# Products of ones at TensorE's stage edges, a reordered output unit and packed row weights in a two-block network

## The diff under test

Extra products whose results are never read (a helper `keep_clock`: the matrix of ones times constants, 128x128 by 128x256) are put on TensorE's queue at the start, at both layers' ends, ahead of the attention stage's first unit, ahead of the router, on both sides of the router's running sums, and before and within the last norm's sums. The first ones, at the start, multiply a chunk of zeros that VectorE sets. The pool half of the fourth output unit moves behind the sums of the head norm. The load of ScalarE's table for the last norm moves ahead of the norm's first square. The row weights are packed to 96 columns, and the first load of the kernel takes only that part (384 KB in place of 1 MB).

```diff
-                sp.dma_start(ring[:, n, :], stream[n]).then_inc(landed[n], 16)
+                part = KC * 96 if n == 0 else UNIT
+                sp.dma_start(ring[:, n, 0:part], stream[n][:, 0:part]).then_inc(landed[n], 16)
...
                 if kind == "rows":
+                    w = slot[:, 0:KC * 96].rearrange("p (k m) -> p k m", k=KC)
...
+            def keep_clock(place, n, width=S):
+                for _ in range(n):
+                    pe.matmul(place, ones, con[:, 0:width], start=True, stop=True, skip_group_check=True)
...
                 elif kind == "norm":
+                    if not lay and not k:
+                        pe.wait_ge(eps_set, 1)
+                        for _ in range(9):
+                            pe.matmul(A[3][:, 0:S], arena[:, Z, 0:P], arena[:, Z, :], start=True, stop=True, skip_group_check=True)
                     for j in range(4 if k or not lay else 0):
                         norm_sum(lay, 4 * k, j)
+                    if not lay and not k:
+                        keep_clock(A[3][:, 0:S], 6)
                 elif kind == "next_sum":
+                    if k == 3:
+                        pe.wait_ge(ple_cp.sem, ple_cp.at(lay, 1))
+                        keep_clock(A[3][:, 0:S], 9)
                     norm_sum(lay + 1, 0, k)
+                    if k == 3:
+                        keep_clock(A[3][:, 0:S], 6)
...
             def norm2(n, pieces=range(4)):
                 for j in pieces:
+                    if n == 4:
+                        keep_clock(G[0][:, 0:S], 2)
                     norm_sum(DEPTH, 4 * (n - 1), j)
...
             ada_cols2(0)
+            keep_clock(A[2][:, 0:S], 8)
             win(0)
...
             values(3)
-            out_products(3, pool, True, False)
             pe.wait_ge(o2_sq, 1)
             pe.wait_ge(sc_exp, 16)
             for hd in range(HEADS2):
                 mm = pe.matmul(A[2 + hd // 2][:, hd % 2 * S:hd % 2 * S + S], ones, arena[:, SQ + hd, :], start=True, stop=True)
             mm.then_inc(o2_ss, 1)
+            out_products(3, pool, True, False)
             pe.wait_ge(o2_fin, 1)
...
             norm2(3, (2, 3))
+            keep_clock(A[2][:, 0:S], 10)
...
+            keep_clock(G[0][:, 0:S], 12)
             pe.wait_ge(r_mem, 1)
...
             mm.then_inc(r_cum, 1)
+            keep_clock(G[0][:, 0:S], 8)
...
+            pe.wait_ge(y2_fin, 1)
+            keep_clock(G[0][:, 0:S], 3)
             norm2(4)
...
# ScalarE
             def norm2(n):
+                if n == 4:
+                    prime()
...
-                    if n > 2 and j == 2:
+                    if n == 3 and j == 2:
                         prime()
...
# VectorE
+            st.done(V.memset(arena[:, Z, :], 0.0))
+            st.wait()
             V.memset(eps[:], EPS).then_inc(eps_set, 1)
...
# host
-    parts = [units(rows)] + [...]
+    packed = np.zeros((1, P, UNIT), np.float32)
+    packed[0, :, :KC * 96] = rows[:, :96].reshape(KC, P, 96).transpose(1, 0, 2).reshape(P, KC * 96)
+    parts = [packed] + [...]
```

More of the change, by code:

```diff
@@ L2739, in layer_units @@
     g = seg["gates"]
-    parts = [units(rows)] + [(units_by_token if k in ("hi", "mv") else units)(seg[k])
+    packed = np.zeros((1, P, UNIT), np.float32)
+    packed[0, :, :KC * 96] = rows[:, :96].reshape(KC, P, 96).transpose(1, 0, 2).reshape(P, KC * 96)
+    parts = [packed] + [(units_by_token if k in ("hi", "mv") else units)(seg[k])
                              for k in ("z", "xbc", "hf", "hq", "hi", "hg", "mq", "mk", "mv", "mo")]
```

## The program it belongs to

```python
# first block, twice
u = rmsnorm(h); parts = split(u @ w_in)            # its small "row" part: dt, i, f (80 columns)
h = h + merged(ssd, hgrn2, mlstm) @ w_out          # three branches of the parts
h = h + gated_conv_ffn(rmsnorm(h))
h = h + (p[l] @ w_ple) * sigmoid(h @ w_ple_gate)
x = rmsnorm(h)
# second block, once
mod = silu(c) @ w_ada + b_ada                      # sh1, sc1, g1, sh2, sc2, g2
z = (rmsnorm(x) * (1 + sc1) + sh1) @ w_in          # q, k, v, pool input
a = rms_norm_per_head(diff_attention(q, k, v))     # four heads
x = x + g1 * (concat([a, multiscale_pool(z)]) @ w_out)
h = rmsnorm(x) * (1 + sc2) + sh2
y = moe(h)                                         # router: 4 groups, 8 experts each, 2 chosen
out = rmsnorm(x + g2 * y)
```

## Baseline

| | before |
|---|---|
| time, median of 3 runs | 2213.29 us (2212.36 to 2214.88) |
| the profiled execution's own time | 2216.68 us |
| its span | 2214.6 us |
| PE busy | 2024.0 us (91%) |
| DVE busy | 1202.5 us (54%) |
| ACT busy | 877.9 us (40%) |
| the chain that ended last, by engine | PE 70%, DMA 14%, DVE 6%, ACT 5%, SPq 3%, issue 2% |
| DMA in the span's last quarter | 422 GB/s in slices 33 to 39 of 40, 285 in the last |

### Its profile

The page is one execution under the profiler, slowest core; times in us unless marked ns, Lnnn a source line. Parts: engine busy times, 40 slices in busy tenths (PEclk is TensorE's granted clock), DMA queues, the critical chain, the costliest instruction groups (busy, mean ns, idle before and its releaser), DMA issues.

```text
span 2214.6 us, 47710 instructions
## 1 busy us (share of the span) xinstructions
PE 2024.0 (91%) x20606; PEld 1723.1 (78%) x20606; DVE 1202.5 (54%) x2113; ACT 877.9 (40%) x1057; POOL 30.8 (1%) x61
## 2 busy tenths in 40 slices
PE   8999999999999999999999999999999767767666
PEld 7998858889999989988588989999887544433333
DVE  5887756388677557887662796875333200000001
ACT  5555533464565455546343555654412200000001
POOL 0000000000000000000000000000000000000000
PEclk9999999999999999999999999999999898888888
DMA  6465333444455545553434444555574799999996
GB/s 239 177 215 179 126 142 134 159 159 177 172 180 190 209 153 176 207 190 133 153 116 161 162 172 172 181 181 197 205 305 161 300 421 422 422 422 422 422 421 285
DMA packets 71496, 499.45 MB, mean 226 GB/s; under 512 B 8384, under 2 KB 8512, under 8 KB 12848
## 3 DMA queue, kind: packets, MB, share of 16 engines
q1 hardware_dynamic: 66384, 481.41, 56.9%
q0 software_dynamic: 4384, 14.75, 2.0%
q10 hardware_dynamic: 576, 1.05, 0.1%
HBM read 496.03 MB, written 1.15 MB: 224 GB/s over the span
## 4 chain that ended last, share of the span: by engine, by line
PE 70%; DMA 14%; DVE 6%; ACT 5%; SPq 3%; issue 2%; DVEq 0%; ACTq 0%
PE bank L875 25%; PE bank L880 12%; DMA ring<-stream 10%; PE bank L885 9%; DMA arena<-stream 4%; SPq L726 3%; PE bank L1117 3%; PE bank L818 2%; PE bank L830 2%; PE bank L863 2%; PE bank L911 2%; PE bank L1372 1%; PE bank L1220 1%; PE bank L868 1%; PE bank L1093 1%
## 5 line engine op out<-in xcount | busy, mean ns | idle before, releaser
L885 PE MATMUL bank<-u,ring 128*128 128x256 f32 x1152 | 256.1, 381 | 0.0
L2317 DVE TENSOR_TENSOR ring_r<-ring,weights_and_u_split 128x2048 fp32r<-128x2048 f32 x88 | 201.6, 2291 | 91.2 <-ACT weights_and_u_split L1739 87.4
L885 PEld LDWEIGHTS bank<-u,ring 128*128 128x128 f32 x1152 | 216.9, 190 | 30.2 <-issue 0.8
L2651 DVE COPY arena<-bank 128x128 f32<-128x128 f32 x32 | 9.3, 291 | 401.7 <-PE bank L1390 401.7
L880 PE MATMUL bank<-weights_and_u_split,ring_r 128*128 128x256 f32 x1592 | 208.9, 283 | 0.0
L875 PE MATMUL bank<-weights_and_u_split,hidden_and_weights_high 128*128 128x256 f32 x1600 | 202.2, 284 | 0.3 <-ACT hidden_and_weights_high L1739 0.3
L1739 ACT ACTIVATE weights_and_u_split<-ring 128x2048 fp32r<-128x2048 f32 x88 | 167.9, 1909 | 82.3 <-PE bank L880 45.0
L875 PEld LDWEIGHTS bank<-weights_and_u_split,hidden_and_weights_high 128*128 128x128 f32 x1600 | 195.4, 192 | 5.2 <-issue 4.3
L880 PEld LDWEIGHTS bank<-weights_and_u_split,ring_r 128*128 128x128 f32 x1592 | 199.0, 192 | 0.0
L2317 DVE TENSOR_TENSOR ring_r<-ring,hidden_and_weights_high 128x2048 fp32r<-128x2048 f32 x60 | 137.0, 2286 | 33.9 <-ACT hidden_and_weights_high L1739 33.9
L1372 PE MATMUL bank<-ring,arena 128*32 128x256 f32 x1008 | 90.1, 488 | 59.5 <-DMA ring<-stream 59.5
(11 more groups left out here) (396 smaller groups left out, 3462.4 us busy)
## 6 DMA issues: line engine op xcount, KB each, us to landing
ring<-stream SPq DMA_DIRECT2D x329, 1024.0 KB, 4.9
arena<-stream SPq DMA_DIRECT2D x128, 1024.0 KB, 26.3
arena<-rows_scratch POOLq DMA_DIRECT2D x48, 256.0 KB, 3.8
h<-x_d ACTq DMA_DIRECT2D x4, 256.0 KB, 5.2
out<-arena SPq DMA_DIRECT2D x2, 512.0 KB, 2.6
con<-con_d SPq DMA_DIRECT2D x1, 976.5 KB, 13.8
arena<-con_d POOLq DMA_DIRECT2D x1, 848.0 KB, 7.2
par<-par_d POOLq DMA_DIRECT2D x2, 422.0 KB, 4.6
```

Of the source, the lines that this page charges most:

```text
L885: mm = pe.matmul(bank[:, c * S:(c + 1) * S], w[:, k, c * P:(c + 1) * P], x[:, k, :], start=(k == 0), stop=(k == KC - 1))
L2317: tt(ring_r[:, POS[k] % RING, :], w, high(k).bitcast(F32), ALU.subtract).then_inc(wlo_ok.sem, 1)
```

## A guess before measuring

TensorE was taken to bound the kernel up to the router, and the experts' weights from there, at some 421 GB/s. The terms summed to 7.8 us saved, for a forecast of 2205.5 us, range 2199.5 to 2211.

## Timing with the edit

About level: a run takes 0.41% more time than it did.

The changed kernel takes 2224.2 us (median of 6 runs, 2222.77 to 2225.34) against 2215.02 us for the kernel before in the same session: a ratio of 1.0041, with a 95% interval of 1.0028 to 1.0054. It is slower by some 9 us. The profiled spans differ by 7.5 us, 2222.1 against 2214.6.

What follows compares the result with a forecast made beforehand.

Steps and rivals of the forecast that it cites:

- The price of a product: Sixteen 128x256 products were taken to cost 3.62 us at the full clock and 6.5 us behind the stage edges.
- The first layer's end: At the second layer's start, fillers fit waits of about 1.9 and 1.7 us; row unit 6.49 to about 3.7: 2.8 saved.
- The edge to the second block: At this edge, 1 us saved by the same means as at the second layer's start: fillers in the waits.
- The head norm and the output units: Pool half fills the 3.73 us wait: sums 1.1 us earlier, 48 products 10.9 in place of 12.31 us; 2.5 together.
- The router: Twelve and eight fillers fit waits of 3.30 and 2.36 us; gathering products could lose 1.5 us; 1 us counted as saved.
- The start: Nine zero products end behind 8.5 us, sums could have begun at 5.93; faster sums only repay that: 0.5 us lost.
- The last norm: At the kernel's end, the earlier table load and the fillers give perhaps 1 us.
- That a lead reaches the end through the experts' stream: Experts begin with full slots and idle queues, so any lead TensorE gains earlier starts their stream sooner and reaches the end.
- The way in which it would end slower: Fillers run at half clock: last norm's 27 products 11 us, router overruns 2.5, start loses 1.3; near 2219 us, chance 0.06 slower.

## Afterwards

### Why the prediction was wrong

The main cause of the measured loss is the time of the extra products on TensorE at three places. At the start and at the second layer's end (with the attention's first unit) they overran the waits that they were to fill; in the last norm they stood behind the wait. The changed trace lost 2.7, 4.1 and 3.8 us there. With the products taken out at these places alone the kernel took 2212.46 us, 0.9985 of the kernel before; the whole change took 1.0041 of it.

The forecast was 2205.5 us, 7.8 us saved. Point by point:

- *The price of a product.* It was read as "sixteen 128x256 products" in 3.62 us, so twelve and eight "take 2.7 and 1.8 us". The row's count is of records, and a float32 product leaves two: those sixteen are eight products, as the code of the norm says (four pieces of two). The twelve took 5.63 us and the eight 3.72, in waits of 3.30 and 2.36 us. This is the step that failed: a product costs 0.45 us at the full clock and 0.8 at half of it, twice what the forecast counted. The overruns at the start, at both layers' ends and around the router follow from it. This step does not account for the whole gap to the forecast: with every count of extra products about halved, which is near what the forecast's price would have filled, the kernel took 2214.33 us, 0.9992 of the kernel before (0.9982 to 1.0001). The loss was gone, the 7.8 us were not won.
- *The first layer's end, 2.8 us to be saved.* The row unit did fall, from 6.49 to 3.62 us. But nine products took 4.05 us in a wait of 1.94 and six 2.75 in one of 1.69, so the edge won only 0.5 us. With four and three products the same edge won 2.8 us in the trace, the forecast's number: mechanism right, fill mis-sized.
- *The edge to the second block (the second layer's end to the attention's first unit), 1 us to be saved.* It lost 4.1. The nine products held the last sums until 1591.06 us, though their squares ended at 1589.23. The six behind the sums stand ahead of the modulation products on TensorE's queue; ScalarE copies those before it squares for the next norm. So their 2.75 us on TensorE held up a square two engines on: from the last sums to the next norm's it took 7.03 us in place of 6.13. The eight before the first unit took 3.72 us in a wait that had been 2.10. With half of the products this edge won 0.3 us; without any it won 1.5, as the products there ran at the full clock.
- *The head norm and the output units, 2.5 us to be saved.* Right, and somewhat more: from attention's first unit to the next norm's sums it took 112.4 us in place of 115.9. Without any extra product it still took 113.0, and the heads' products 10.63 us in place of 12.31, so the pool half behind the head sums does most of this alone.
- *The router, 1 us to be saved.* It won 1.1, but not as forecast; that the numbers agree is luck. From the transposes to the running sums it took 7.36 us in place of 6.88, and from there to the gathering 4.21 in place of 3.22, so both groups overran; the quicker logits ahead of them and the gathering itself (3.63 to 1.99 us) repaid it. With half of the products, which left idle times of 0.27 and 0.42 us and overran nothing, it won only 0.4 us: from the norm's sums to the transposes it took 15.5 us, as before, and an idle time of 1.29 us stood ahead of the last record of the gathering.
- *The start, 0.5 us to be lost.* It lost 2.7. Nine products of zeros took 7.15 us at half clock, from 4.54 to 11.69, where the forecast had them take 3.5, and the sums could have begun near 6. That the packed weights are not waited for was right.
- *The last norm, 1 us to be saved.* It lost 3.8. Here a second step failed, the overlap: the products did not fill the wait, which stayed at 2.56 us (2.44 before), as TensorE took up its queue no earlier than before. Eleven products stood ahead of and among the eight of the sums; with five in their place it still lost 2.2 us. The earlier table load showed no gain: without any extra products the last norm took 17.5 us to the end, as before (17.4).
- *That a lead reaches the end through the experts' stream.* Right: the stream took 454.0 us with either start.
- *The way in which it would end slower*, the extra products running at half clock, came true for the zeros at the start and for the first five of the last norm; the rest of them ran at the full clock and cost time all the same. The forecast's number for that case, near 2219 us, was below the 2224.2 measured.

Unchanged code took different times too. The two layers lost 2.0 us in the changed trace; the second layer alone lost 1.9 with half of the products and 3.7 with the products at the three places taken out. The traces show where: at a few stages behind a wait of TensorE, the same products run at half clock in one kernel's trace and at full clock in another's, and a few waits differ by 0.6 to 1.3 us. Of the 3.7 us, 2.9 arise at one such stage of the second layer, where 48 records up to the next products took 10.99 us in place of 8.05; without any extra products that stage lost 1.7 us and a later one won 1.5. So a gain or loss of one place, read from one trace of each kernel, can be off by 1 to 3 us, and the cause of the whole loss rests on the runs: 1.0041 of the kernel before with all extra products, 0.9985 without those at the three places. What stays open is why such a stage falls to half clock in one trace and not in another, by chance or because the stages ahead of it moved, and so how much of a gain at a layer's edge arrives at the end.

### What to carry to other kernels

Before work is put into a wait, divide the row's busy time by the number of instructions in the code, not by the row's count, and set that beside the wait itself; what overran a wait here came out as lost time. Look also at what stands behind the filler on the same queue and who waits for that. Moving real work into the wait, as the pool half here, kept the clock at no cost; the fillers that stood behind the wait, in the last norm, lost time with eleven products and with five. And before a gain of 1 or 2 us is read from one trace, look at whether unchanged stages ran at the same clock in both.

### What the runs showed of the hardware

After the idle start full speed came late. In the changed kernel all 18 records of zeros ran at half speed, 0.40 us each, from 4.54 to 11.69 us, and the sums behind them at the full one (3.62 us for 16); with eight records from 5.50 us the sums ran at full speed from 8.97 on; without any, the sums began at 5.6 to 5.9 us and took 5.43 to 6.54 us over their own sixteen. The profile's granted clock does not show this start, as the busy times by stretch of the changed kernel tell (PEclk, the granted clock, is the third number from the end):

```profile
4.00:12.00 8.00, 7.46 (x21) 6.06 (x22) 0.00 (x0) 2.52 (x4) 0.00 (x0) 1.00 0.92 301
...
2204.00:2215.00 11.00, 10.16 (x38) 8.32 (x38) 1.54 (x4) 2.09 (x4) 0.00 (x0) 0.84 0.01 3
```

It stands at 1.00 where the records take 0.40 us each; the 0.84 of the last norm does agree with its records, which are slow first and fast then (it was 0.59 over the last norm before). So the duration of a known product is the surer reading. TensorE's queue also moved no earlier at the experts' end, whatever it had waited for: the idle time ahead of the last norm was 2.44 to 2.62 us with and without the extra products, although VectorE had finished the first two chunks at 2203.13 us, 1.5 us before the first of them started. In all five traces a load of 16 KB on the instruction queue begins in the last 0.15 us before this idle time (at 2201.90 us in the changed kernel, 2198.22 before) and takes some 1.1 us. Whether TensorE waits for it no run here shows.

Unchanged code did not keep the same clock from kernel to kernel. Behind the same wait of 2.63 us in the second layer, TensorE's timeline in the kernel before, and then in the kernel without the extra products at the three places, shows the same products:

```profile
1084.64 1.15 PE L1043 MATMUL bank<-arena 128*64 128x64 f32 x32 [2.63 <-DVE arena L2198]
1085.72 7.13 PE L830 MATMUL bank<-ring,u 128*128 128x512 f32 x16
...
1081.60 1.97 PE L1061 MATMUL bank<-arena 128*64 128x64 f32 x32 [2.63 <-DVE arena L2226]
1083.51 9.24 PE L832 MATMUL bank<-ring,u 128*128 128x512 f32 x16
```

The granted clock agrees here: 1.00 from 1084 to 1090 us before, 0.52 from 1082 to 1088 us in the other.
